# The 24 gate columns of the sparse attention computed with tokens as rows, in one unit with half of the differential attention's values

## What was changed

The unit of the gates is gone. The differential values are made in three units in place of two: columns 0 to 255 over all eight blocks of the contraction, then columns 256 to 511 together with the 24 gate columns (280 columns), over four blocks and again four. The gates come out with tokens as rows, so their transposition is gone; ScalarE puts them through tanh in the evacuation of each of the four tiles, and VectorE scales them once, in a new step `gates`. That step and part 3 of the compressed scores now stand 11 to 14 slots after the units of this stage, beside the differential attention. The two `scores` stand 3 and 7 slots after the keys' unit, where they stood 1 and 5 slots after the gates' unit.

```diff
--- before.py
+++ after.py
@@ -144,8 +144,11 @@
     kv_u = Unit("cmp_kv", [(rows_of(w1in, 0, ND, C_KV, 256), 0, 256)], ND, 256,
                 [Tile(0, P, "cmp", 0), Tile(P, P, "cmp", 1)])
     nk_u, nv_u = two_parts("nsa_k", 256, 512, "kd"), two_parts("nsa_v", 384, 640, "vd")
-    ng_u = Unit("nsa_gate", [(rows_of(w1in, 0, ND, C_NG - 96, 120), 0, 120)], ND, 120, [Tile(0, 120, "ng", 0)])
-    dv_u = token_units("diff_v", w1in, C_DV, "dv", 0)
+    dv_u = [Unit("diff_v", [(rows_of(w1in, 0, ND, C_DV, 256), 0, 256)], ND, 256,
+                 [Tile(0, P, "dv", (0, i)) for i in range(NT)], token=True)]
+    gate_tiles = [Tile(0, P, "dv_ng", (1, i)) for i in range(NT)]
+    dv_u += [Unit("diff_v_nsa_gate", [(rows_of(w1in, k, 4, C_DV + 256, 256), 0, 256), (rows_of(w1in, k, 4, C_NG, 24), 256, 24)],
+                  4, 280, gate_tiles, k0=k, first=k == 0, last=k == 4, token=True) for k in (0, 4)]
     out1_u = token_units("out_1", a["w_out"][0], 0, "residual", 0) + token_units("out_1", a["w_out"][0], 512, "residual", 1)
     iq_u, q_u, cb_u, cc_u, cx_u = ([feature_unit(name, w2in, c0, kind, j) for j in range(2)] for name, c0, kind in (
         ("index_q", C_IQ, "iq"), ("q", C_Q, "q2"), ("conv_b", C_CB, "cb"), ("conv_c", C_CC, "cc"), ("conv_x", C_CX, "cx")))
@@ -205,7 +208,7 @@
         while pending:
             tick()
 
-    order = (dq_u[:1] + [kv_u] + dk_u[:1] + dq_u[1:] + dk_u[1:] + nq_u + [ng_u, nk_u] + dv_u + [nv_u] + nz_u + z_u
+    order = (dq_u[:1] + [kv_u] + dk_u[:1] + dq_u[1:] + dk_u[1:] + nq_u + [nk_u] + dv_u + [nv_u] + nz_u + z_u
              + out1_u + iq_u + [kik_u] + q_u + cb_u + cc_u + cx_u + gate_u + branch_u + out2_u + ffn_u + down_u)
     beside_attention = nv_u, *nz_u, *z_u, *gate_u[3:]
     hi_in_pieces = order[0], *beside_attention, out1_u[0], branch_u[0]
@@ -235,7 +238,7 @@
             count["ax"] += 1
         t.ax_waits = ax_left.get(t.ax, [])
 
-    NORM, AUX_COPY = ("dq", "dk", "nq", "kd"), ("vd", "ng", "viw")
+    NORM, AUX_COPY = ("dq", "dk", "nq", "kd"), ("vd", "viw")
     AUXB = [(2, 3)]
 
     def evacuated(t):
@@ -306,10 +309,6 @@
             for n, t in enumerate(group):
                 later(1 + 2 * n, lambda t=t: aux(t))
                 later(2 + 2 * n, lambda t=t: finish(t))
-            return
-        if group[0].kind == "ng":
-            later(2, lambda: [aux(t) for t in group])
-            later(4, lambda: [finish(t) for t in group])
             return
         if group[0].kind in NORM:
             later(1, lambda: sums(group))
@@ -520,14 +519,14 @@
         waits = left[6] + left[7]
         left[6] = left[7] = [("cmp_lg_done", b + 1)]
         emit("cmp", b=b, part=0, waits=waits)
-        for part in range(1, 4):
+        for part in range(1, 3):
             later(part, lambda part=part: emit("cmp", b=b, part=part, waits=None))
 
     later(2, cmp_values)
-    project(nq_u + [ng_u], RING4, 4)
-    later(1, lambda: scores(0))
-    later(5, lambda: scores(1))
-    project([nk_u] + dv_u, RING4, 4)
+    project(nq_u + [nk_u], RING4, 4)
+    later(3, lambda: scores(0))
+    later(7, lambda: scores(1))
+    project(dv_u, RING4, 4)
     flush()
 
 
@@ -550,6 +549,9 @@
 
         return before
 
+    later(11, lambda: emit("gates"))
+    for b in range(2):
+        later(12 + 2 * b, lambda b=b: emit("cmp", b=b, part=3, waits=None))
     project([nv_u] + nz_u[:1], RING2, 2, ahead("diff", steps_left["diff"], 2))
     attend("diff", steps_left["diff"])
 
@@ -1098,9 +1100,7 @@
                     wait_free(sc, t.ax_waits)
                     if t.ax[0] == "late":
                         sc.wait_ge(flat_done, 4)
-                    if kind == "ng":
-                        act_fn(scratch(t), src, ACT.Tanh, scale=0.5).then_inc(aux_in, 1)
-                    elif kind in NORM and idx % 2:
+                    if kind in NORM and idx % 2:
                         act_fn(scratch(t)[0:DH, :], src[DH:P, :], ACT.Square)
                         act_fn(scratch(t)[DH:P, :], src[0:DH, :], ACT.Square).then_inc(aux_in, 1)
                     else:
@@ -1111,7 +1111,10 @@
                         sc.wait_ge(aux_done, t.auxes)
                     act_fn(mix(idx + (4 if kind == "nz" else 0)), src, ACT.Tanh, scale=0.5).then_inc(sc_evac, 1)
                 if kind == "dv":
-                    act_fn(dv[:, idx[1], :], src, ACT.Copy).then_inc(sc_evac, 1)
+                    act_fn(dv[:, idx[1], 0:256], src[:, 0:256], ACT.Copy).then_inc(sc_evac, 1)
+                if kind == "dv_ng":
+                    act_fn(dv[:, idx[1], 256:T], src[:, 0:256], ACT.Copy)
+                    act_fn(ngt[:, idx[1], :], src[:, 256:280], ACT.Tanh, scale=0.5).then_inc(sc_evac, 1)
                 if kind == "iq":
                     act_fn(iq[:, idx, :], src, ACT.Copy).then_inc(sc_evac, 1)
                 if kind == "q2":
@@ -1404,8 +1407,6 @@
                 ve.wait_ge(aux_done, t.aux)
                 if t.kind == "vd":
                     v.tensor_copy(vd[:, t.idx, :, :], blocks).then_inc(aux_copied, 1)
-                elif t.kind == "ng":
-                    v.tensor_scalar(ngt[:, :, :], blocks[:, :, 96:120], 0.25, 0.25, ALU.mult, ALU.add).then_inc(aux_copied, 1)
                 else:
                     v.tensor_copy(v2, blocks[:, :, 0:DH])
                     v.tensor_scalar(iw, blocks[:, :, DH:DH + 8], 8 ** -0.5 * DH ** -0.5, None, ALU.mult)\
@@ -1631,6 +1632,9 @@
                     chain(v.reciprocal(kc[:, :], kc[:, :]))
                     v.scalar_tensor_tensor(kc_t[:, :], bank[KEY_BANK][:, 0:2 * NCMP], col[:, R_GKC:R_GKC + 1], kc[:, :],
                                            ALU.mult, ALU.mult).then_inc(kc_done, 1)
+                if kind == "gates":
+                    ve.wait_ge(sc_evac, gate_tiles[-1].sc)
+                    chain(v.tensor_scalar(ngt[:, :, :], ngt[:, :, :], 0.25, 0.25, ALU.mult, ALU.add))
                 if kind == "cmp" and e["part"] in (1, 3):
                     compressed(e["b"], e["part"])
                 if kind == "diff_norm":
@@ -1728,7 +1732,7 @@
                     for p, (stationary, moving) in enumerate(operands_):
                         if fresh is not None and j == 0 and p < 2:
                             wait_free(pe, [(h_hi_at, h_lo_at)[p][fresh, u.k0 + k]])
-                        ins = mm(bank[t.bank][0:t.m, :], stationary, moving, start=s and p == 0, stop=e and p == 2,
+                        ins = mm(bank[t.bank][0:t.m, 0:u.width if u.token else T], stationary, moving, start=s and p == 0, stop=e and p == 2,
                                  skip_group_check=u.token)
                 if last:
                     ins.then_inc(tile_done, 1)
@@ -1817,7 +1821,7 @@
                     if job.n > 1:
                         pe.wait_ge(diff_evac, job.n - 1)
                     if job.n == 0:
-                        pe.wait_ge(sc_evac, dv_u[1].tiles[-1].sc)
+                        pe.wait_ge(sc_evac, gate_tiles[-1].sc)
                     for p, (g, i) in enumerate(job.parts):
                         for j in range(i + 1):
                             o = job.offset(p) + P * j
```

## The program it belongs to

```python
h = rms_norm(x, norm_g)
proj = h @ w_in                      # 512 x 3864
dq, dk, dv, dz, nq, nkv, nz, ng = jnp.split(proj, IN_SPLITS, axis=-1)
...
kc = rms_norm(compress(nkv[0], ...)); vc = compress(nkv[1], ...)
k_slc = rms_norm(nkv[2]); k_win = rms_norm(nkv[4])
o_cmp, p_cmp = compressed_attention(nq, kc, vc)    # softmax over 31 compressed keys
o_slc = selected_attention(nq, k_slc, nkv[3], sel_idx, slopes)
o_win = window_attention(nq, k_win, nkv[5], slopes)
g = jax.nn.sigmoid(ng)               # 512 x 24
o_nsa = g[0] * o_cmp + g[1] * o_slc + g[2] * o_win
```

## Baseline

| what | before |
|---|---|
| median of 3 runs | 1070.03 us (1069.95 to 1070.61) |
| the profiled execution, its own time | 1070.45 us |
| its span in the profile | 1068.6 us |
| TensorE busy (matmul) | 1053.1 us, 99% |
| TensorE weight load | 834.3 us, 78% |
| VectorE busy | 492.6 us, 46% |
| ScalarE busy | 456.1 us, 43% |
| GpSimd busy | 399.2 us, 37% |
| chain of waits that ended last | TensorE 90%, VectorE 5%, ScalarE 2% |
| granted TensorE clock | 0.999 of full speed |

### Its profile

The page is one execution under the profiler, slowest core; times in us unless marked ns, Lnnn a source line. Parts: engine busy times, 40 slices in busy tenths (PEclk is TensorE's granted clock), DMA queues, the critical chain, the costliest instruction groups (busy, mean ns, idle before and its releaser), DMA issues.

```text
span 1068.6 us, 14209 instructions
## 1 busy us (share of the span) xinstructions
PE 1053.1 (99%) x5440; PEld 834.3 (78%) x5440; DVE 492.6 (46%) x1035; ACT 456.1 (43%) x785; POOL 399.2 (37%) x300
## 2 busy tenths in 40 slices
PE   8999999999999999999999999999999999999997
PEld 6777776867678876788777888888888888888886
DVE  4754798675671515998588235230000000032434
ACT  6455657676663424323366423342222122233532
POOL 3644530001023342545100154533544444465671
PEclk9999999999999999999999999999999999999999
DMA  8632221111123232233221223223232232323231
GB/s 285 194 98 80 79 74 46 40 41 41 40 74 122 53 99 79 79 102 96 79 79 40 79 79 112 86 79 118 79 114 83 91 105 86 110 79 99 84 113 79
DMA packets 83667, 96.09 MB, mean 90 GB/s; under 512 B 8089, under 2 KB 68722, under 8 KB 83610
## 3 DMA queue, kind: packets, MB, share of 16 engines
q1 hardware_dynamic: 83050, 93.20, 27.7%
q0 software_dynamic: 560, 2.12, 0.6%
HBM read 93.20 MB, written 2.12 MB: 89 GB/s over the span
## 4 chain that ended last, share of the span: by engine, by line
PE 90%; DVE 5%; ACT 2%; SPq 1%; issue 1%; DMA 0%; POOL 0%; DVEq 0%; ACTq 0%
PE bank L1731 54%; PE bank L2022 22%; PE bank L1776 4%; PE bank L1807 3%; PE bank L1848 3%; DVE L L1395 1%; PE bank L1824 1%; PE bank L2003 1%; PE bank L1881 1%; DVE L L1445 1%; SPq L945 1%; PE bank L1958 1%; ACT L L1187 0%; PE bank L1758 0%; DVE w_lo L1613 0%
## 5 line engine op out<-in xcount | busy, mean ns | idle before, releaser
L1012 POOL TENSOR_TENSOR w_lo<-raw,w_hi 128x512 fp32r<-128x512 f32 (+1 forms) x190 | 267.1, 1436 | 442.8 <-ACT w_hi L1072 430.2
L1731 PE MATMUL bank<-h_hi,w_hi 128*128 128x512 f32 (+1 forms) x584 | 235.0, 402 | 2.1 <-DVE h_lo L1655 1.6
L1731 PE MATMUL bank<-h_hi,w_lo 128*128 128x512 f32 (+1 forms) x584 | 228.3, 391 | 0.0
L1731 PE MATMUL bank<-h_lo,w_hi 128*128 128x512 f32 (+1 forms) x584 | 228.0, 390 | 0.0
L1072 ACT ACTIVATE w_hi<-raw 128x512 fp32r<-128x512 f32 (+3 forms) x94 | 112.1, 1222 | 120.5 <-PE bank L1731 116.9
L1050 POOL TENSOR_TENSOR w_lo<-raw,w_hi 128x512 fp32r<-128x512 f32 x88 | 110.7, 1290 | 133.9 <-ACT w_hi L1281 67.0
L2022 PE MATMUL bank<-h_hi,w_hi 128*128 128x512 f32 x352 | 137.2, 390 | 0.9 <-DVE h_lo L1655 0.9
L1731 PEld LDWEIGHTS bank<-h_hi,w_hi 128*128 128x128 f32 (+1 forms) x584 | 109.3, 187 | 35.7 <-issue 8.5
L2022 PE MATMUL bank<-h_hi,w_lo 128*128 128x512 f32 x352 | 137.1, 390 | 0.0
L2022 PE MATMUL bank<-h_lo,w_hi 128*128 128x512 f32 x352 | 137.1, 390 | 0.0
L1731 PE MATMUL bank<-w_hi,h_hi 128*128 128x512 f32 x336 | 131.1, 390 | 0.0
(11 more groups left out here) (192 smaller groups left out, 1220.8 us busy)
## 6 DMA issues: line engine op xcount, KB each, us to landing
raw<-in_w_in SPq DMA_DIRECT2D x30, 1024.0 KB, 5.3
raw<-in_w_ffn_gate SPq DMA_DIRECT2D x11, 1024.0 KB, 5.3
raw<-in_w_ffn_up SPq DMA_DIRECT2D x11, 1024.0 KB, 5.4
raw<-in_w_out SPq DMA_DIRECT2D x8, 1024.0 KB, 5.0
raw<-in_w_ffn_down SPq DMA_DIRECT2D x8, 1024.0 KB, 5.0
pool<-in_cmp_w SPq DMA_DIRECT2D x4, 1024.0 KB, 9.3
raw<-in_w_in SPq DMA_DIRECT2D x6, 512.0 KB, 5.5
raw<-in_w_ffn_down SPq DMA_DIRECT2D x4, 768.0 KB, 4.5
```

The costliest lines, as they stand in the source:

```text
L1012: nc.gpsimd.tensor_tensor(w_lo[:, u.n % 2, cols], raw[:, u.n % 2, cols], w_hi[:, u.n % 2, cols].bitcast(F32), ALU.subtract).then_inc(lo_do ...
L1731: ins = mm(bank[t.bank][0:t.m, :], stationary, moving, start=s and p == 0, stop=e and p == 2, skip_group_check=u.token)
```

## Forecast, written ahead of the run

TensorE was taken to bound this stage; a 7.1 us wait less savings of 3.7 and 0.8 us gave +2.6 us, plus perhaps a few tenths for moved work. Forecast 1072.8 us, range 1068.8 to 1076.0.

## On the chip

Run time went up by 0.65%.

The changed kernel takes 1076.86 us (median of 6 runs, 1076.17 to 1077.69), the kernel before on the same chip 1069.85 us (1069.70 to 1070.61). The ratio is 1.0065, with a 95% interval of 1.0054 to 1.0075: slower by 7.0 us.

The account below looks back on a forecast made before the run.

Parts of the forecast that it names:

- Narrow matmuls: TensorE's projections ahead of the attention: 24.0 us of 256- and 280-column matmuls replace 27.7 us, saving 3.7 us.
- The wait for the keys' low part: TensorE's wait of about 0.8 us should go, because the split of the keys starts a unit earlier.
- The wait for the banks: TensorE reaches the second scores at 13.2 us, VectorE frees their banks at 20.3 us: 7.1 us of waiting.
- The sum: Net change before the attention: 7.1 us wait, less 3.7 us matmuls, less 0.8 us low-part wait, +2.6 us.
- The work moved beside the attention: Part 3 and the gates' scaling load VectorE beside the attention with some 5 us, perhaps adding a few tenths.
- Two ways were named for a faster outcome: VectorE reaches the keys' finish earlier, or the attention regains TensorE's loss: 1069 or 1065.5 us; chance of faster 0.16.

## Afterwards

### Why the direction was right and the size wrong

The main cause of the outcome: the change put VectorE's finish of the keys (11.6 us) ahead of the emptying of the banks that TensorE needs for its second compressed scores. TensorE stood for 6.4 us, its clock fell to half, and the matmuls after the wait lost another 4.0 us. With the first scores put two slots earlier, and nothing else changed, the kernel took 1067.22 us in place of 1076.86 us. With the wait kept, but filled with unused matmuls, the clock stayed at 1.00 and the kernel took 1073.19 us.

Step by step:

- Narrow matmuls. The prediction had 0.12 us for a matmul of 256 columns and 0.13 us for one of 280, from eight 256-column matmuls of another place, and from that a saving of 3.7 us with the gates' own unit and transposition gone. Measured at the full clock: 0.120 us and 0.128 us apart. Right. The 192 narrow ones cost 96 x 0.120 + 96 x 0.128 = 23.8 us at that clock, against 21.8 us of wide ones, 5.4 us of gates and 0.3 us of transposition.
- The wait for the keys' low part, put at 0.8 us, went as foretold. But in the trace before it cost only 0.6 us: 0.84 us from start to start, less the 0.23 us that a matmul takes in a row of them.

```profile
115.38 0.40 PE L1731 MATMUL bank<-h_hi,w_lo 128*120 128x512 f32 x1
116.22 0.47 PE L1731 MATMUL bank<-h_hi,w_hi 128*128 128x512 f32 x1 [0.44 <-POOL w_lo L1012]
```

- The wait for the banks. It was to begin 13.2 us and to end 20.3 us after the keys' unit, 7.1 us long. It was 6.4 us long. The chain was the one foretold: sums, evacuation and roots, both keys' finish (11.55 us, from 126.58 to 138.13), then part 1 of the scores. That part took 2.3 us in place of the 2.9 us read from the trace before. Its last operation took 0.68 us, where the trace before has 1.42 us. Right in mechanism, 0.7 us too long.

```profile
138.23 1.42 DVE L1550 TENSOR_TENSOR pool<-pool,st 128x496 f32<-128x496 f32 x1
```

- The price of the wait. This is the step that failed. The sum, 7.1 - 3.7 - 0.8 = +2.6 us, took the wait at its length and every matmul after it at the full clock. The trace before had a granted clock of 1.00 in every stretch, and TensorE's longest wait in it was 2.7 us, at the kernel's start, so its rows held no matmul at the lower clock and no price for one. After 6.4 us idle the clock was at 0.50 for 8.8 us: the 32 score matmuls took 3.62 us in place of 1.98, twelve matmuls of 256 columns cost 0.213 us in place of 0.120, and about eleven of 280 columns 0.233 in place of 0.128. That is 1.6 + 1.1 + 1.15 = 3.9 us. With the wait filled by unused matmuls the same stretch took 16.49 us in place of 20.49 us, and the kernel 1073.19 us. With 4.0 us added, the forecast of 1072.8 us would have come to 1076.8 us, close to the 1076.86 us measured; that it would be so close is partly luck, as the smaller misses of this list nearly cancel. The Trainium skill, TensorE: Matmul & The Clock Gate, section "Wait — 56ns, not 53.3ns?", has N / 1.2 GHz between matmuls of N columns while the array is cold. The trace agrees: 0.213 us for 256 and 0.233 us for 280 columns.
- The entrance of the attention. The sum had no term for it. TensorE waits 0.55 us there for the tanh of the last gate tile. In both kernels the attention may start only when banks 3 to 7 are free, and the values' tiles take banks 0 to 3 in turn. With the gates' own tile gone the turn is shifted by one: the last of the values' tiles lies in bank 3, where before it lay in bank 0 and the attention did not wait for it. This is read from the program and agrees with the wait in the trace; no run put the tile into another bank.
- The work moved beside the attention. A few tenths were foretold, 0.8 us were lost: the lag behind the kernel before grew from 6.25 to 7.02 us at the transposes that wait for VectorE, behind the moved parts 3. With these parts moved to the attention's start (and the first scores early) that wait was gone, but the scores waited 3.5 us for VectorE instead, the half clock behind this wait cost 1.5 us more, and the kernel took 1070.46 us in place of 1067.22 us. The place of such work does matter, and a stretch mean of 63.4 us busy of 85.2 doesn't show it.
- Two ways were named for a faster outcome, and neither happened. VectorE did not come to the keys' finish earlier: it began 5.96 us after the keys' unit, where 5.8 us was forecast. And the loss was not regained in the attention: the lag shrank nowhere by more than 0.1 us.

The books, from the sums of the second queries' unit (99.48 us before, 99.15 us after) to the start of the attention (154.79 and 161.03 us): +6.4 wait, +3.9 clock, +0.55 entrance, -3.7 matmuls, -0.6 low part, together +6.55 us; measured +6.57 us. The changed kernel was 0.33 us ahead at their beginning and loses 0.8 us later: 7.0 us in all, the difference of the two spans.

### What to carry to other kernels

Where a change reorders work that several engines share, price the waits of the engine that sets the end twice: once by their length, and once by what its clock loses behind them, which here was another 4.0 us on a wait of 6.4 us, and 1.5 us on a wait of 3.5 us in another place. A trace without a long wait has no row for that price, so add it as a term of its own as soon as a wait of this length comes out of the sum. And before a saving in matmuls is booked, follow each engine's own order through the new plan: here one line of the plan, two slots earlier, turned a loss of 7.0 us into a gain of 2.7 us with the same matmuls.

### What the runs showed of the hardware

- The half clock lasted 8.8 us after the wait of 6.4 us, from 140.5 to 149.3 us, though TensorE was busy for all of it. After a wait of 3.5 us, in the kernel with parts 3 at the attention's start, it lasted 3.3 us, from 164.3 to 167.6 us. 27 matmuls of 512 columns in the wait of 6.4 us kept the clock at 1.00, and small ones (31 columns, 64 rows) behind them did not bring it down.
- Matmuls with new weights each are 0.227, 0.128 and 0.120 us apart at 512, 280 and 256 columns at the full clock. That is about 0.42 ns a column (0.107 us more for 256 more columns) and about 0.013 us for each matmul. At the half clock they are 0.213 us apart at 256 columns, 0.83 ns a column, with nothing left over.
- The loads of the weights didn't bound the 256-column matmuls, though each load is on record for 0.19 us and the matmuls are only 0.12 us apart.
